# Interleaving intra-chunk and state products of gated linear attention, and an earlier QK-norm refinement

### What does this kernel compute?

```python
u = rms_norm(h, g_mix);  z = u @ w_in        # -> gq gk gv gg ga mq mk mv
# GLA, per head, chunks n of 64 tokens
A = where(causal, einsum('ncd,njd->ncj', q_dec, k_inv), 0)
o_intra = einsum('ncj,nje->nce', A, v)
o_inter = einsum('ncd,nde->nce', q_dec, s_prev)   # s_prev of chunk 0 is zero
o_gla = rms_norm(o_intra + o_inter) * silu(gg)
# MoBA: with 256 tokens there is one block, so causal softmax attention
q = rope(rms_norm(mq), positions);  k = rope(rms_norm(mk), positions)
o_moba = softmax(causal(q k^T * hd**-0.5)) @ v
h = h + concat(o_gla, o_moba) @ w_out
h = h + square(relu(rms_norm(h) @ w_up)) @ w_down
h = h + sigmoid(rms_norm(h) @ w_gate) * rms_norm(p @ w_pp)
```

### What does the change do?

Two orders are changed; no instruction is added or taken away. On VectorE the refinement of `rs_q` and its scaling (five operations on 128x8) stand after `rope_low(0, rope_q)` and ahead of `split(10)`, where they stood between `split(14)` and `split(15)`. On TensorE each full product of the GLA output is followed at once by the small products that add to the same 128 columns, where all 8 full ones came first and the 12 small ones behind them. Each full product now has `start=True` and `stop=True` for its own columns; before, only the first one of a bank had `start=True`.

```diff
             rope_low(0, rope_q)
+            dve.wait_ge(rough_qk, 1)
+            link(refine(rs_q[:, :], ss_q[:, :], nq[:, :]))
+
+            link(nc.vector.tensor_scalar(rs_q[:, :], rs_q[:, :], HD ** -0.5, None, ALU.mult))
             split(10)
             split(11)
...
             split(14)
-            dve.wait_ge(rough_qk, 1)
-            link(refine(rs_q[:, :], ss_q[:, :], nq[:, :]))
-
-            link(nc.vector.tensor_scalar(rs_q[:, :], rs_q[:, :], HD ** -0.5, None, ALU.mult))
             split(15)
...
             for par in range(2):
+                r = slice(par * DK, (par + 1) * DK)
                 for t in range(T):
                     for a in range(2):
                         hd = 2 * a + par
                         c = (t * 2 + a) * DV
                         nc.tensor.matmul(ps[:, 4 + par, c:c + DV], a_T[:, par, t, a, :], z[:, Z_GV, t, hd * DV:(hd + 1) * DV],
-                                         start=(t, a) == (0, 0), stop=False, skip_group_check=True)
-            for par in range(2):
-                r = slice(par * DK, (par + 1) * DK)
-                for n in range(1, 4):
-                    t, m = n // 2, n % 2
-                    for a in range(2):
-                        c = (t * 2 + a) * DV
-                        mm = nc.tensor.matmul(ps[m * CHUNK:(m + 1) * CHUNK, 4 + par, c:c + DV],
-                                              qd_T[r, a, t, m * CHUNK:(m + 1) * CHUNK], state[r, n - 1, a, :],
-                                              start=False, stop=True, skip_group_check=True)
+                                         start=True, stop=True)
+                        for m in range(2):
+                            n = 2 * t + m
+                            if n:
+                                mm = nc.tensor.matmul(ps[m * CHUNK:(m + 1) * CHUNK, 4 + par, c:c + DV],
+                                                      qd_T[r, a, t, m * CHUNK:(m + 1) * CHUNK], state[r, n - 1, a, :],
+                                                      start=False, stop=True, skip_group_check=True)
             mm.then_inc(o_done, 1)
```

### What did one profiled run look like?

How to read it: one execution, slowest core, us unless ns; L and a number is a source line. 1 busy time by engine, 2 the same in 40 slices (tenths; PEclk the granted TensorE clock), 3 DMA queues, 4 the chain that set the end, 5 groups by cost and what they waited for, 6 DMA issues and landing times.

```text
span 337.0 us, 4485 instructions
## 1 busy us (share of the span) xinstructions
PE 329.4 (98%) x1591; PEld 271.3 (80%) x1591; DVE 214.3 (64%) x303; ACT 184.1 (55%) x258; POOL 23.3 (7%) x33
## 2 busy tenths in 40 slices
PE   7899999999999999999999999999999999999994
PEld 3688888887888888888888888888888888888883
DVE  2777999567884587856554555455545554646853
ACT  3786965577545638644454454454544544635841
POOL 4033530000800000000000000000000000000000
PEclk9999999999999999999999999999999999999999
DMA  8896677733435363665566566555565555650002
GB/s 262 269 394 222 189 248 202 236 127 124 126 122 181 117 197 102 218 206 197 167 195 191 176 188 198 174 189 181 187 188 185 187 193 179 190 178 8 2 36 88
DMA packets 27326, 59.13 MB, mean 175 GB/s; under 512 B 3448, under 2 KB 4528, under 8 KB 27312
## 3 DMA queue, kind: packets, MB, share of 16 engines
q1 hardware_dynamic: 27296, 58.93, 54.3%
q10 hardware_dynamic: 16, 0.00, 0.0%
HBM read 57.88 MB, written 1.05 MB: 175 GB/s over the span
## 4 chain that ended last, share of the span: by engine, by line
PE 94%; DMA 2%; SPq 2%; DVE 1%; ACT 0%; issue 0%; DVEq 0%
PE ps L942 27%; PE ps L946 27%; PE ps L943 27%; PE ps L1201 2%; DMA w_raw<-in_w_in 2%; PE ps L964 2%; PE ps L970 1%; PE ps L1255 1%; PE ps L1253 1%; PE ps L1254 1%; PE ps L1123 1%; PE ps L1047 1%; PE ps L1072 1%; PE ps L1170 1%; PE ps L1089 0%; PE ps L1131 0%
## 5 line engine op out<-in xcount | busy, mean ns | idle before, releaser
L826 DVE TENSOR_TENSOR w_lo<-w_raw,w_hi 128x1024 fp32r<-128x1024 f32 x56 | 68.5, 1225 | 68.0 <-ACT w_hi L499 67.9
L499 ACT ACTIVATE w_hi<-w_raw 128x1024 fp32r<-128x1024 f32 x56 | 59.3, 1062 | 77.3 <-PE ps L946 76.5
L942 PE MATMUL ps<-w_hi,act_hi 128*128 128x512 f32 x232 | 92.5, 399 | 1.0 <-DVE w_lo L546 1.0
L946 PE MATMUL ps<-w_hi,act_lo 128*128 128x512 f32 x232 | 90.5, 390 | 0.0
L943 PE MATMUL ps<-w_lo,act_hi 128*128 128x512 f32 x232 | 90.4, 389 | 0.0
L546 DVE TENSOR_TENSOR w_lo<-w_raw,w_hi 128x1024 fp32r<-128x1024 f32 x50 | 62.7, 1265 | 28.9 <-ACT w_hi L300 28.7
L300 ACT ACTIVATE w_hi<-w_raw 128x1024 fp32r<-128x1024 f32 x50 | 52.7, 1059 | 35.7 <-PE ps L946 33.3
L942 PE MATMUL ps<-w_hi,mix_hi 128*128 128x512 f32 x160 | 62.6, 391 | 0.0
L943 PE MATMUL ps<-w_lo,mix_hi 128*128 128x512 f32 x160 | 62.3, 389 | 0.0
L942 PEld LDWEIGHTS ps<-w_hi,act_hi 128*128 128x128 f32 x232 | 43.6, 188 | 10.4 <-issue 1.9
L946 PEld LDWEIGHTS ps<-w_hi,act_lo 128*128 128x128 f32 x232 | 43.5, 188 | 9.3
(11 more groups left out here) (216 smaller groups left out, 274.2 us busy)
## 6 DMA issues: line engine op xcount, KB each, us to landing
w_raw<-in_w_up SPq DMA_DIRECT2D x32, 512.0 KB, 3.7
w_raw<-in_w_down SPq DMA_DIRECT2D x32, 512.0 KB, 3.3
w_raw<-in_w_in SPq DMA_DIRECT2D x24, 512.0 KB, 5.5
w_raw<-in_w_out SPq DMA_DIRECT2D x8, 512.0 KB, 3.6
w_raw<-in_w_ple_gate SPq DMA_DIRECT2D x8, 512.0 KB, 3.9
h<-in_x SPq DMA_DIRECT2D x2, 512.0 KB, 3.8
w_raw<-in_w_ple_proj SPq DMA_DIRECT2D x2, 512.0 KB, 5.0
out<-z SPq DMA_DIRECT2D x3, 256.0 KB, 2.0
```

The source lines that it names most:

```text
L499: nc.scalar.activation(w_hi[:, v % PAIRS, :], w_raw[:, v % RAW, :], ACT.Copy).then_inc(hi_done, 1)
L826: nc.vector.tensor_tensor(w_lo[:, v % PAIRS, :], w_raw[:, v % RAW, :], w_hi[:, v % PAIRS, :].bitcast(F32), ALU.subtract).then_inc(lo_done, 1)
L942: nc.tensor.matmul(ps[:, bank(t, n), :], sh, wh[:, k, w], start=first and k == 0, stop=False)
L946: mm = nc.tensor.matmul(ps[:, bank(t, n), :], sl, wh[:, k, w], start=False, stop=last and k == kn - 1)
```

### What were the times without the change?

| | before |
|---|---|
| median of 3 runs | 338.61 us |
| profiled execution | 338.78 us |
| its span | 337.0 us, 4485 instructions |
| TensorE matmul busy | 329.4 us (98%) |
| TensorE weight load busy | 271.3 us (80%) |
| VectorE busy | 214.3 us (64%) |
| ScalarE busy | 184.1 us (55%) |
| TensorE in the chain that ended last | 94% |
| granted TensorE clock | 9 of tenths (90% or more) in all 40 slices |

### Did it help?

Change in run time: +1.3%.

The changed kernel takes 343.25 us (median of 4 runs, 343.14 to 343.45) against 338.39 us (338.06 to 338.78): 4.86 us more, a ratio of 1.0133 (95% interval 1.012 to 1.0145). It is slower, as forecast, but by four times the forecast amount, and far outside the range.

What follows compares the result with a forecast made beforehand. TensorE, busy 98% of the span, was taken as the bound. Lost overlap (0.1 to 0.55 us) plus turns (0.35 to 1.2) made 0.5 to 1.75 us more, 1.2 in the middle, VectorE nothing: 339.8 us, range 338.5 to 340.9.

Steps and rivals of the forecast that it cites:

- TensorE sets the time, so an addition there reaches the end: Whole kernel: TensorE busy for 98% of the span, so changes to its stream reach the end nearly one for one.
- Less overlap between small products, 0.1 to 0.55 us: GLA output products: small ones separated by full ones overlap less, stream 3.4 to 3.85 us, 0.1 to 0.55 us more.
- The forecast's count of 32 record times: New GLA product stream: low end of 32 to 36 record times of 107 ns, 3.4 to 3.85 us.
- The price of going between shapes: GLA product stream: 7 added turns from small to full, at an estimated 0.05 to 0.17 us each, 0.35 to 1.2 us.
- The prediction's own way to another end: GLA products: turns between shapes cost nothing, t = 1 pairs overlap fully; stream about 3.4 us, kernel 338.7 us, not slower.
- The five VectorE operations are 1.01 us and hidden by slack: VectorE ahead of split(10): five moved operations, 1.01 us together, delay two splits that stay ahead of TensorE; given nothing.

### Why was the prediction wrong?

The prediction was 339.8 us, with a range from 338.5 to 340.9; 343.25 us were measured. It had the direction and the place of the larger loss right. The main cause of the slower time is that full 128x128 products and small 64x64 ones alternate on TensorE: the stretch of the 20 GLA products grew from 3.29 to 6.05 us. The prediction put 1.2 us on the product order and nothing on the moved VectorE operations; measured one by one they cost 2.7 and 1.7 us (341.25 and 340.17 us against 338.51).

**TensorE sets the time, so an addition there reaches the end: right.** After the GLA products the changed kernel takes 249.55 us to the end, and the kernel before took 249.45. With the products in the new order and nothing else changed, the kernel took 341.25 us against 338.51.

**Less overlap between small products, 0.1 to 0.55 us: right.** Four orders of the same 20 products were traced. Counting each place where the array goes from a 128x128 product to a 64x64 one or back, the following weight product included:

| order of the 20 products | changes of shape | length of the stream |
|---|---|---|
| all full, then all small (before) | 2 | 3.29 us |
| four rounds of two full and their small ones | 8 | 4.70 us |
| small ones one full product behind | 14 | 5.71 us |
| small ones right behind their full one (the change) | 16 | 6.05 us |

Between the last three, one change of shape is worth (6.05 - 4.70) / 8 = 0.17 us. From the first to the second, 6 changes would be 1.01 us by that, and 1.41 were added; the 0.4 us that is left is put down to the small products, which overlap less once their one block is broken up. It is the same in all three broken orders, and inside what was forecast. The forecast's count of 32 record times, for small products that overlap fully on the two column halves, is the one that held: at 111 ns they are 3.55 us, against 3.15 us for the old stream without the 0.14 us of its one inner change. Within a round the overlap is complete: two small products for each of the two column halves took 0.59 us, two for one half alone 0.58.

**The price of going between shapes: wrong, and the main cause of the miss on this half.** The prediction counted 7 added turns, only those from small to full, at 0.05 to 0.17 us, from a gap of 0.17 us in the weight loads. There are 14 added, as going from full to small costs too, and each is worth 0.17 us on average by the table: 2.4 us instead of 0.35 to 1.2. In the chain of the changed kernel a full product in the alternation costs 0.42 us where it costs 0.22 in a run of its own kind, and a small block 0.36 where a further product in it adds 0.22: 0.20 us one way, 0.14 the other. The page before could have told: the same weight product takes 0.43 us behind the small products and 0.23 us behind full-size transposes, so the price of a turn was to be read as 0.20, and the way back could not be taken as free. The chain before (start us, us, what), transposes and then the small products ahead of the weight product:

```profile
54.69 0.87 PE ps L1047 x8
55.56 0.23 PE ps L942
...
86.04 1.51 PE ps L1131 x24
87.55 0.43 PE ps L942
```

Two things in the traces fit an array that runs empty at a change, though no run here shows the emptying itself. In the kernel before, a full-size record lasts 275 ns on average, with an end that is modelled, and another starts every 111 ns, so some 160 ns of each is hidden only while the next record may follow at once. And the weight load for the first full product, which follows its own shape, starts 0.23 us ahead of that product (83.87 and 84.10), while at each of the two changes load and product start together (both at 85.97, both at 87.48).

Two other causes fell. A small product does not wait for the sum that it adds to: with each small product one full product behind, the stream was 5.71 us, and full products, which wait for no sum, still cost 0.42 us. The new `start` and `stop` flags cost nothing that shows: this order had the old ones. The prediction's own way to another end, changes of shape that cost nothing, would have left a stream of 3.4 us.

The Trainium skill states this as a rule in "TensorEngine Tiling (Array Packing)", section "Key Properties": "Changing tiling mode (not just tile) drains the TensorE", while different tiles of one mode run in parallel. The trace agrees with both parts as far as it goes: about 0.17 us for each change of mode, and no time for the second column half within a block.

**The five VectorE operations are 1.01 us and hidden by slack: wrong, in size and in effect.** The prediction gave the five moved operations (the refinement of the queries' norm factor, ahead of the low half of weight tile 10, split(10)) no cost, as TensorE would still find that low half ready. Their length was taken from their old place and carried to a new one where GpSimd works. There GpSimd's two rope products of 1.3 us each begin at 41.07 and 42.33; the third tiny operation lasts 1.28 us and the fourth 1.21 us, each ending with a GpSimd product, against 0.17 us for each at the old place. The five end at 43.85 instead of the forecast 41.6, split(10) ends at 45.12 where 42.9 was forecast, and TensorE, which wanted it at 43.6, waits 1.5 us. That GpSimd is the cause was shown by holding it back: with the refinement early and GpSimd's two products started after the next low half as well, split(11), both operations took 0.17 us and the kernel 338.34 us, against 340.17 with the refinement early alone and 338.51 for the kernel before. The trace before had a sign of it that the prediction did not use: two low halves in a row at this place took 3.46 us there, where two take 2.36 elsewhere, 1.1 us more, while GpSimd's products ran. There VectorE was held once; the two tiny operations in a row were held twice, 2.15 us together, and ahead of a low half that TensorE waits for.

The Trainium skill, "SBUF — State Buffer", section "Who interferes with whom", has VectorE and GpSimd share a pair of ports as an exclusive lock: an operation with two SBUF inputs, or a `tensor_scalar` in a two-port mode, blocks until the GpSimd operation that came first has finished. By that rule the hold does not depend on the size of the VectorE operation. The trace agrees: operations of 8 columns were held 1.1 and 1.0 us. No run here shows which mode the first of them, a `tensor_scalar`, ran in.

**The sum.** By the profile 2.76 of the 4.50 us of span are the product order, of which 14 changes of shape at 0.17 us are 2.4 and lost overlap 0.4, and 1.64 us are the later start of the products, mostly TensorE's 1.5 us wait for split(10). The main cause of the slower time is thus that small and full products alternate, 2.7 us with nothing else changed; the second, 1.7 us, is that tiny VectorE operations came to stand beside GpSimd's.

### What carries over to other kernels?

Before you interleave matmuls of different tile shapes, count the changes of shape in both directions and price each by a place in the trace where one shape already follows the other; here 14 of them cost more than all 12 small products had taken together. Put products of one shape together, even where they add to sums of another.

A short VectorE operation keeps its length only beside the same neighbours. Look at what GpSimd does at the new place: each tiny operation may be held for most of a GpSimd operation (1.1 and 1.0 of 1.3 us here), and what stands behind it inherits the delay, so place such chains where GpSimd rests or where nothing waits for VectorE.

### What did the runs show that was not expected?

- In the orders where full and small products take turns, a small block took the same time with two column halves as with one: 0.36 to 0.37 us with two or four records, 0.58 and 0.59 us with four or eight. The overlap of 64x64 products on different column halves is complete even within such short blocks.
- Going from full to small costs 0.14 us and from small to full 0.20 us, at full granted clock; the wait is not idle time in the profile, where TensorE reads busy for 6.05 of 6.05 us in the stretch.
- VectorE held by GpSimd also reads as busy: the two held operations of the changed kernel are shown as 1.28 and 1.21 us long, with 0.02 us of idle time ahead of each, where 0.17 us each is their length without GpSimd.
- GpSimd's products stretch too when VectorE's two-input operations start first. In the kernel before the two beside the low halves last 2.02 and 2.29 us, and the second one with GpSimd held back 2.34 us, against 1.30 and 1.29 us in the changed kernel.
